# Gate units with the 512 latent tokens as one moving operand and the context tile token-major

### What is the reference?

```
gates = jax.nn.sigmoid(h @ p["w_mgate"])          # (T, 1024) @ (1024, 4 * 1024)
merged = None
for i, y in enumerate(branches):
    term = gates[..., i * D_MODEL:(i + 1) * D_MODEL] * (y @ p["w_branch"][i])   # (T, 256) @ (256, 1024)
    merged = term if merged is None else merged + term
out = merged @ p["w_out"]
```

### What was edited?

A gate chunk has three units now in place of four. The first takes the 128 context tokens for all 256 columns of the chunk: the tokens are stationary and the weights move, 256 wide, in the gate and in the branch product, and the result stands in `merged` tokens by channels. The other two take one block of 128 output channels each, with the weights stationary and the 512 latent tokens moving. Each pass of these two stands in the plan as two pieces of four steps, and the due times are counted in ticks (5 for a whole pass, 3 for a piece). `spread` places the side work by columns of moving operand instead of by steps. The second `tg` buffer lies in `catb`, the gate rows have moved within `work`. Before the output projection the context tile of `merged` is turned by 8 transposes for each layer, from which its high and low parts are made; its split comes in the last chunk, that of the second tile behind the last unit (both stood ahead of the last unit before).

```diff
+def columns(steps):
+
+    n = 0
+    for s in steps:
+        if isinstance(s, Step) and s.kind in ("pass", "ztok", "zfeat", "gate", "branch"):
+            u = s.of if s.kind == "pass" else s
+            width = (512 if u.blk < 2 else CW) if u.kind in ("gate", "branch") else HALF if u.kind == "zfeat" else CW * (1 + u.pi)
+            n += (3 * 2 if s.kind == "branch" else s.seg[1] - s.seg[0]) * (width + 32)
+    return n
+
+
 def spread(main, side):
 
-    out, at = [], 0
-    for i, m in enumerate(main):
+    out, at, done, total = [], 0, 0, sum(columns(m) for m in main)
+    for m in main:
         out += m
-        upto = (i + 1) * len(side) // len(main)
+        done += columns(m)
+        upto = done * len(side) // total
         for s in side[at:upto]:
             out += s
         at = upto
...
         def gates(i, pi, q):
             c = chunk(l, "w_mgate", i * DM + q * CW, branch=i)
-            return c, [[Step("gate", l=l, n=c.n, blk=b, half=h),
-                        Step("branch", l=l, n=c.n, blk=b, half=h, j=2 * q + b, pi=pi)]
-                       for b in range(2) for h in range(2)]
+            return c, [[Step("gate", l=l, n=c.n, blk=b),
+                        Step("branch", l=l, n=c.n, blk=b, j=2 * q + b % 2, pi=pi)] for b in (2, 0, 1)]
...
                 for k, u in enumerate(us):
-                    out += [[("chunk", c, 2, 1)] * (k == 0) + [Step("pass", l=l, n=c.n, q=0, of=u[0])], [Step("pass", l=l, n=c.n, q=1, of=u[0])], u]
+                    segs = [(0, KT)]
+                    if u[0].kind == "gate" and u[0].blk < 2:
+                        segs = [(0, KT // 2), (KT // 2, KT)]
+                    steps = []
+                    for q in range(3):
+                        for seg in segs:
+                            steps.append(Step("pass", l=l, n=c.n, q=q, of=u[0]))
+                            steps[-1].seg = seg
+                    u[0].seg = segs[-1]
+                    out += [[("chunk", c, 2, 1)] * (k == 0 and i == 0) + [s] for i, s in enumerate(steps[:-1])] + [u]
             return out
...
         for t in range(NT):
-            u[2 + 7 * t] = u[2 + 7 * t] + [Step("xload", l=l, t=t)]
+            u[2 + 9 * t] = u[2 + 9 * t] + [Step("xload", l=l, t=t)]
         for c in range(2):
-            u[36 + 4 * c] = u[36 + 4 * c] + [Step("gate_in", l=l, c=c)]
-        for t in range(2):
-            u[45 + t] = u[45 + t] + [Step("msplit", l=l, t=t)]
-        body += flat(u)
+            u[44 + 5 * c] = u[44 + 5 * c] + [Step("gate_in", l=l, c=c)]
+        u[49] = u[49] + [Step("msplit", l=l, t=0)]
+        body += flat(u) + [Step("msplit", l=l, t=1)]
...
+        tgs = [tg[:, :], catb[:, 512:1024]]
...
-        gate_bc = work[:, PT:PT + 2048].rearrange("p (c n) -> p c n", c=2)
+        gate_bc = work[:, E + 2048:E + 4096].rearrange("p (c n) -> p c n", c=2)
...
-                        nc.scalar.activation(tg[:, s.tg % 2, :], g[:, 0:HALF], ACT.Tanh, scale=0.5).then_inc(big_evac, 1)
+                        n = 512 if s.blk < 2 else CW
+                        nc.scalar.activation(tgs[s.tg % 2][:, 0:n], g[:, 0:n], ACT.Tanh, scale=0.5).then_inc(big_evac, 1)
...
+                elif k == "msplit" and s.t == 0:
+                    act.wait_ge(mt_done, s.l + 1)
+                    nc.scalar.activation(h_hi[:, :, 0:P], TP[:, :].rearrange("p (k n) -> p k n", k=KT), ACT.Copy).then_inc(mh_done, 1)
...
                 elif k == "branch":
-                    half = slice(s.half * HALF, (s.half + 1) * HALF)
                     dve.wait_ge(bk_done, s.bk + 1)
                     dve.wait_ge(big_evac, s.before["big_act"])
-                    t_ = tg[:, s.tg % 2, :]
+                    if s.blk < 2:
+                        t_, prod, dst = tgs[s.tg % 2], BK[:, :], merged[:, s.j, P:TOK]
+                    else:
+                        t_, prod = (x.rearrange("p (b n) -> p b n", b=2) for x in (tgs[s.tg % 2][:, 0:CW], BK[:, 0:CW]))
+                        dst = merged[:, s.j:s.j + 2, 0:P]
                     if s.pi == 0:
-                        if s.j == 0 and s.half == 0:
+                        if s.j == 0:
                             dve.wait_ge(yh_done, s.before["ysplit"])
-                        V.scalar_tensor_tensor(out=merged[:, s.j, half], in0=t_, scalar=1.0, in1=BK[:, 0:HALF], op0=ALU.add,
-                                               op1=ALU.mult).then_inc(tg_used, 1)
+                        V.scalar_tensor_tensor(out=dst, in0=t_, scalar=1.0, in1=prod, op0=ALU.add, op1=ALU.mult).then_inc(tg_used, 1)
                     else:
-                        V.scalar_tensor_tensor(out=t_, in0=t_, scalar=1.0, in1=BK[:, 0:HALF], op0=ALU.add,
-                                               op1=ALU.mult).then_inc(bk_evac, 1)
+                        V.scalar_tensor_tensor(out=t_, in0=t_, scalar=1.0, in1=prod, op0=ALU.add, op1=ALU.mult).then_inc(bk_evac, 1)
                         dve.wait_ge(bk_evac, s.before["bkd"] + 1)
                         dve.wait_ge(tg_used, s.tg)
-                        V.tensor_tensor(merged[:, s.j, half], merged[:, s.j, half], t_, ALU.add).then_inc(tg_used, 1)
+                        V.tensor_tensor(dst, dst, t_, ALU.add).then_inc(tg_used, 1)
...
+                elif k == "msplit" and s.t == 0:
+                    dve.wait_ge(mh_done, NT * s.l + 1)
+                    V.tensor_tensor(h_lo[:, :, 0:P], TP[:, :].rearrange("p (k n) -> p k n", k=KT), h_hi[:, :, 0:P].bitcast(F32),
+                                    ALU.subtract).then_inc(ml_done, 1)
...
-                    token = s.kind in ("ztok", "out")
+                    token = s.kind in ("ztok", "out") or s.kind == "gate" and s.blk == 2
...
-                        half = slice(s.half * HALF, (s.half + 1) * HALF)
+                        toks = slice(P, TOK) if s.kind == "gate" else slice(s.half * HALF, (s.half + 1) * HALF)
                         c = slice(s.blk * P, (s.blk + 1) * P)
                         order = [(w_hi, h_hi), (w_hi, h_lo), (w_lo, h_hi)]
...
+                            ins = mm(g[:, 0:toks.stop - toks.start], a[:, w, kt, c], b[:, kt, toks], start=first, stop=last)
...
-                    pe.wait_ge(yl_done, s.before["ysplit"] - 1 + s.half)
+                    pe.wait_ge(yl_done, s.before["ysplit"] - (s.blk == 2))
                     pe.wait_ge(lo_done, s.pieces)
-                    half = slice(s.half * HALF, (s.half + 1) * HALF)
                     c = slice(s.blk * P, (s.blk + 1) * P)
                     w = s.n % 2
                     for i, (a, b) in enumerate([(w_hi, y_hi), (w_hi, y_lo), (w_lo, y_hi)]):
                         for kt in range(2):
-                            ins = mm(BK[:, 0:HALF], a[:, w, KT + kt, c], b[:, kt, half], start=i == 0 and kt == 0, stop=i == 2 and kt == 1)
+                            first, last = i == 0 and kt == 0, i == 2 and kt == 1
+                            if s.blk == 2:
+                                ins = mm(BK[:, 0:CW], b[:, kt, 0:P], a[:, w, KT + kt, :], start=first, stop=last)
+                            else:
+                                ins = mm(BK[:, :], a[:, w, KT + kt, c], b[:, kt, P:TOK], start=first, stop=last)
                     ins.then_inc(bk_done, 1)
+                if k == "msplit" and s.t == 0:
+                    tp_free(s)
+                    pe.wait_ge(tg_used, s.before["tg"])
+                    for kt in range(KT):
+                        ins = nc.tensor.transpose(TP[:, kt * P:(kt + 1) * P], merged[:, kt, 0:P], ident)
+                    ins.then_inc(mt_done, 1)
```

More of the change, by code:

```diff
@@ L34 @@
 WK = KT + 2
+TICKS, HALF_TICKS = 5, 3
 EPS = 1e-6
@@ L61, in __init__ @@
         self.what, self.part, self.comps, self.src, self.col, self.branch = what, part, comps, src, col, branch
+        self.seg = (0, KT)
         self.c, self.blk, self.half, self.j, self.pi, self.dest, self.b, self.k, self.q = c, blk, half, j, pi, dest, b, k, q
+def columns(steps):
[6 more added lines that the diff above has]
+    return n
 def spread(main, side):
-    out, at = [], 0
-    for i, m in enumerate(main):
+    out, at, done, total = [], 0, 0, sum(columns(m) for m in main)
+    for m in main:
         out += m
-        upto = (i + 1) * len(side) // len(main)
+        done += columns(m)
+        upto = done * len(side) // total
         for s in side[at:upto]:
@@ L368, in make_plan @@
                 load = Step("asplit", l=l, c=a, half=kh)
-                due.append((passes + delay + 1, load))
-                due += [(passes + 7 + 1 * i, Step("adav", l=l, c=a, half=kh, part=i, of=load)) for i in range(4)]
-                due += [(passes + 13 + i, Step("adas", l=l, c=a, half=i)) for i in range(2 * kh)]
+                due.append((passes + TICKS * (delay + 1), load))
+                due += [(passes + TICKS * (7 + i), Step("adav", l=l, c=a, half=kh, part=i, of=load)) for i in range(4)]
+                due += [(passes + TICKS * (13 + i), Step("adas", l=l, c=a, half=i)) for i in range(2 * kh)]
             if c.n in nxt:
```

(65 more changed lines are left out.)

1 line of the change is left out of this document (removed).

### Where does the old version spend its time?

One profiled execution on the slowest core, in us unless ns is written; L12 is line 12 of the kernel. 1 busy time (PEld: TensorE's weight loads), 2 busy tenths in 40 slices (PEclk: granted clock), 3 DMA queues, 4 the chain that ended last, 5 costly groups with the idle time before them and its releaser, 6 DMA issues.

```text
span 1349.5 us, 25256 instructions
## 1 busy us (share of the span) xinstructions
PE 1321.6 (98%) x9325; PEld 1248.2 (92%) x9325; DVE 890.0 (66%) x1825; ACT 563.4 (42%) x1256; POOL 78.2 (6%) x99
## 2 busy tenths in 40 slices
PE   5899999999999999999999999999999999999997
PEld 2899999989998999999889999999999999999986
DVE  2687786457665589857875777654766657764355
ACT  1675565234553322223354666532455423223241
POOL 1000000010000001100010000001100000001000
PEclk9999999999999999999999999999999999999999
DMA  9422212122113333365442212122220143214322
GB/s 345 157 64 67 79 40 71 64 73 92 32 33 129 106 111 102 113 176 173 153 148 63 68 40 79 41 63 78 79 71 33 57 146 111 79 40 126 127 77 78
DMA packets 102397, 127.72 MB, mean 95 GB/s; under 512 B 4140, under 2 KB 84744, under 8 KB 102280
## 3 DMA queue, kind: packets, MB, share of 16 engines
q1 hardware_dynamic: 98088, 112.47, 25.6%
q0 software_dynamic: 4192, 13.65, 3.3%
HBM read 119.80 MB, written 6.31 MB: 93 GB/s over the span
## 4 chain that ended last, share of the span: by engine, by line
PE 96%; DVE 1%; issue 1%; DMA 1%; ACT 0%; SPq 0%; POOL 0%; DVEq 0%; ACTq 0%; POOLq 0%
PE G L1615 48%; PE G L1611 15%; PE G L1613 10%; PE BK L1630 8%; PE TO L1731 3%; PE TP L1717 3%; PE S L1708 2%; PE TP L1688 1%; PE S L1710 1%; PE S L1711 1%; PE BK L1645 1%; PE TP L1676 1%; DMA early_raw<-in_w_ada 1%; PE TO L1750 1%; PE S L1664 1%
## 5 line engine op out<-in xcount | busy, mean ns | idle before, releaser
L1615 PE MATMUL G<-h_hi,w_hi 128*128 128x320 f32 x1472 | 249.8, 312 | 0.0
L1615 PE MATMUL G<-h_hi,w_lo 128*128 128x320 f32 x1472 | 248.7, 311 | 0.0
L1615 PE MATMUL G<-h_lo,w_hi 128*128 128x320 f32 x1472 | 246.6, 310 | 0.0
L1228 DVE TENSOR_TENSOR w_lo<-w_raw,w_hi 128x512 fp32r<-128x512 f32 x312 | 205.7, 685 | 49.3 <-ACT w_hi L985 48.8
L1615 PEld LDWEIGHTS G<-h_lo,w_hi 128*128 128x128 f32 x1472 | 222.9, 188 | 0.0
L1615 PEld LDWEIGHTS G<-h_hi,w_hi 128*128 128x128 f32 x1472 | 221.3, 188 | 1.2 <-issue 0.7
L1615 PEld LDWEIGHTS G<-h_hi,w_lo 128*128 128x128 f32 x1472 | 222.0, 188 | 0.0
L985 ACT ACTIVATE w_hi<-w_raw 128x512 fp32r<-128x512 f32 x312 | 181.9, 624 | 54.1 <-DMA w_raw<-in_w_branch 32.4
L1080 ACT ACTIVATE tg<-G 128x320 f32<-128x320 f32 x128 | 55.6, 434 | 214.8 <-PE G L1615 209.2
L1127 ACT ACTIVATE work<-S,neg_max 128x640 f32<-128x640 f32 (+1 forms) x120 | 85.1, 709 | 119.8 <-DVE neg_max L1422 105.9
L1338 DVE SCALAR_TENSOR_TENSOR tg<-tg,BK 128x320 f32<-128x320 f32 x96 | 46.7, 487 | 101.9 <-PE BK L1630 92.3
(11 more groups left out here) (251 smaller groups left out, 1857.4 us busy)
## 6 DMA issues: line engine op xcount, KB each, us to landing
w_raw<-in_w_mgate SPq DMA_DIRECT2D x32, 1024.0 KB, 5.4
w_raw<-in_w_in SPq DMA_DIRECT2D x29, 1024.0 KB, 5.4
w_raw<-in_w_ada SPq DMA_DIRECT2D x17, 1024.0 KB, 5.1
w_raw<-in_w_branch SPq DMA_DIRECT2D x32, 256.0 KB, 5.6
w_raw<-in_w_out SPq DMA_DIRECT2D x8, 1024.0 KB, 5.0
early_raw<-in_w_ada SPq DMA_DIRECT2D x6, 1024.0 KB, 10.6
work<-gate_rows POOLq DMA_DIRECT2D x4, 512.0 KB, 4.9
za<-in_x_prompt POOLq DMA_DIRECT2D x2, 512.0 KB, 8.0
```

The costliest lines, as they stand in the source:

```text
L1228: V.tensor_tensor(w_lo[:, s.n % 2, a:b, :], raw_rows(s), w_hi[:, s.n % 2, a:b, :].bitcast(F32), ALU.subtract).then_inc(lo_done, 1)
L1615: ins = mm(g[:, 0:HALF], a[:, w, kt, c], b[:, kt, half], start=first, stop=last)
```

### What were the times without the change?

| what | before |
|---|---|
| time, median of three runs | 1351.69 us |
| span of the profiled execution (its own time lies within the same runs) | 1349.5 us |
| TensorE busy | 1321.6 us, 98% |
| VectorE busy | 890.0 us, 66% |
| ScalarE busy | 563.4 us, 42% |
| TensorE's share of the chain that ended last | 96% |
| gate and feature products, 128x320, 4416 of them | 745 us busy |
| branch products, 128x320, 768 of them | 175 us busy |
| TensorE's longest waits | 7.5 us for the first table, 2.9 us for early weights, 2.5 us for `h_hi`, 1.4 us for `q_stack` |
| granted TensorE clock, by slices of 100 us | 1.00 |

### What was predicted before the run?

TensorE was taken to bound the kernel, busy for 1321.6 of 1349.5 us, so the pace of products counts. Sum: 1351.7 - 13.1 (products) + 1.4 (transposes) + 1.0 (late split) = 1341.0 us, range 1337 to 1348 us.

### What happened to the run time?

The kernel now needs 2.3% more time.

| | median, us | range, us | ratio to before, 95% interval |
|---|---|---|---|
| before | 1351.37 | 1351.01 to 1352.26 (4 runs) | |
| after | 1382.91 | 1381.4 to 1384.43 (4 runs) | 1.0232 (1.0218 to 1.0247) |

The change makes the kernel 31.5 us slower. I had forecast 1341 us, 11 us faster, and a range of 1337 to 1348 us.

What follows compares the result with a forecast made beforehand.

Steps and rivals of the forecast that it cites:

- The interleaved attention work keeps its place by time, so I expect no change there: Attention side work between TensorE's dense passes: claimed to stay where it was in time, with no change in the sum.
- ScalarE and VectorE get fewer, longer instructions and keep their slack: Work of ScalarE and VectorE: fewer but longer instructions, slack kept, no term in the sum.
- The saving in products: Gate chunks on TensorE: 17.60 us falls to 17.19 us each, 13.1 us less over 32 chunks.
- The turn of the context tile: Eight added transposes in each layer: about 0.7 us a layer, 1.4 us more in both layers.
- The late split of the second tile: Split waits for the last unit, little covered by the output projection's first unit: 0.5 us allowed in each layer.
- The way to the other side that I named: `BK` must be emptied within 2.9 us; TensorE waiting 0.5 us in each chunk gives about 1357 us; slower: chance 0.05.

### Why was the prediction wrong?

**The main cause.** The kernel became 31.5 us slower (1382.9 us against 1351.4) because the side work of attention and retention, which stands between the passes of the large products, is placed by columns of moving operand now and no longer by number of steps, and groups that depend on each other now follow one another too closely on TensorE. TensorE's idle time rose from 20.2 to 50.7 us, and the ends of products ahead of such waits cost 5.5 us more. With the spread by steps put back and everything else as changed, the kernel took 1355.1 us: 28 of the 31.5 us were gone.

**The step that failed** is "The interleaved attention work keeps its place by time, so I expect no change there". The mean distance did stay (2.2 us before, 2.1 after, in the second branch), but not each distance. The plan gives a group to the first step that reaches its share of the columns. The steps were 1.2 and 2.1 us long before and are 0.9 to 2.3 us now, so that a long step ending with a branch product can take two groups, and the next group can follow a 0.9 us piece later. Counted in the order of the plan, the least distance in the second branch was 2.05 us before; now 4 pairs stand at 0 and 8 at less than 1.0 us, and that stage, from the projection ahead of it to the one behind, went from 145.5 to 156.5 us (starts at 273.92 and 419.39 us before, 273.17 and 429.67 us after, on TensorE); both layers together lost 22.2 us there. The chain from one group to the next (scores, maximum, exponential, scaling, transpose) goes through VectorE and ScalarE, and where it isn't hidden behind dense work TensorE stands still, by up to 1.7 us at one transpose. Keeping two groups from sharing a step brought only 2 us (1380.8 us), since 0.9 us is nearly as bad as 0; the most even placement by the same count of columns brought it to 1357.3 us. In the kernel before, the spread by columns alone cost 7.6 us (1359.4 us).

**"ScalarE and VectorE get fewer, longer instructions and keep their slack"** was right for the sums (VectorE busy for 883.7 us in place of 890.0) and wrong for what matters. An engine with a third of its time free still makes others wait if its instructions come in a bad order. VectorE's product and sum for a branch unit run for 1.38 us in a row ahead of the side chain's steps. With half of that work left out the changed kernel took 1373.5 us, with the side steps moved ahead of it on VectorE alone 1373.3 us; so this is worth about 9.5 us, but only where the groups already stand too close. With the spread by steps the same reordering brought 1 us.

**The saving in products** was right. A gate chunk without side work takes 17.22 us (17.19 were forecast). Over the kernel it comes to 12.8 us (13.1 forecast), counted as 960 fewer products at 13.3 ns each.

**The turn of the context tile** was forecast at 1.4 us and takes 1.8: 0.79 us for eight transposes and 0.12 us more in the pass behind them, in each layer.

**The late split of the second tile** was forecast at 0.5 us a layer. TensorE starts the output projection's second unit 0.50 us late in the first layer and 0.49 us in the second, since ScalarE converts that tile first and the weights after it; the first layer loses 0.18 us more on the low part of the weights.

**The way to the other side that I named**, the one bank `BK` emptied too late for the context unit (1357 us), isn't among the waits: the branch products wait for `y_lo` (1.9 us) and `w_lo` (1.3 us), and in no listed wait for VectorE's product. That versions with mended placement took 1355 to 1357 us is chance.

**What was left out of the sum** even with good placement: a pass that goes on behind transposes or behind the products `TO` loses more when its columns are wide (0.10 to 0.12 us with 512, 0.07 to 0.08 with 320 and 256), 3.4 us more in all with the spread by steps, and the second branch's key and query steps, retention and the splits of `y` each add waits. With even placement, the context unit second in its chunk and VectorE's side steps first, the kernel took 1352.6 us (ratio to before 1.0007, 0.9999 to 1.0016). So against the 12.8 us saved in products stand 4.6 us of idle time, 3.5 us behind side work, 1.1 us ahead of waits, 1.4 us more of side work and 3.0 us in the rest (starts and single gaps, not explained further). Together they are 13.6 us, more than the gain, and no version that was run beats the kernel before.

**Open:** with the spread by steps and the passes of the latent units left whole, loads and splits due as early as in the kernel before, the kernel took 1392.1 us. Whether fewer places for side groups cost this or splits that fall due in larger lots isn't known; some 5 us of it are a granted clock of 0.5 behind long waits, an estimate. Open too are what VectorE's order brings to the version of 1352.6 us, and why VectorE's new order makes the kernel before 4.3 us slower.

### What carries over to other kernels?

Where small dependent steps are threaded through dense work, their distances are part of the design: when the dense units change in length, work out the least distance between dependent groups, not the mean, and hold it against the length of the chain between them. A rule that places steps by accumulated work gives uneven distances as soon as the steps are of unequal length. A saving read from the pace of products is what the engine could save; first ask what else hangs on the order of its instructions, and change units and placement in two runs.

### What did the runs show of the hardware?

A product of `G` or `BK`, each with its own load of 128 by 128 stationary values, takes (columns + 32) / 2.4 ns at the granted clock of 1.00. That is a fit to three widths: 120, 146.7 and 226.5 ns were measured for 256, 320 and 512 columns. A transpose of 128 by 128 is outside it: eight took 0.79 us, 99 ns each.

Changing a stream of such products for a few transposes and back costs more than the transposes' own pace: the next eight products take 1.93 us in place of 1.81 at 512 columns, and 1.25 in place of 1.17 at 320. Behind scores `S` eight products of 320 columns lose nothing (median of 108 places in the kernel before).

A wait costs TensorE 0.16 to 0.18 us more than the profile puts it at (median over the listed waits), since the end of the product ahead of it counts as busy.

Where TensorE had waited for long, the granted clock could fall to 0.5 (1.2 GHz): the eight products behind a wait of 1.92 us and eight short products took 3.52 us, and 1.81 at 1.00 (2.4 GHz).
